# Host-side input layouts (x also transposed, column-blocked weights, one router array) and an opening in eighths and quarters, in a two-layer decoder trunk

**Profile.** One profiled execution on the slowest core, in us unless ns is written; L12 is line 12 of the kernel. 1 busy time (PEld: TensorE's weight loads), 2 busy tenths in 40 slices (PEclk: granted clock), 3 DMA queues, 4 the chain that ended last, 5 costly groups with the idle time before them and its releaser, 6 DMA issues.

```text
span 1088.5 us, 30531 instructions
## 1 busy us (share of the span) xinstructions
PE 819.8 (75%) x13955; PEld 640.7 (59%) x13956; DVE 321.6 (30%) x803; ACT 190.5 (17%) x364; POOL 10.3 (1%) x32
## 2 busy tenths in 40 slices
PE   8999996757667675776899998875767666676865
PEld 7887774545445454554699976654545444454643
DVE  5666531111111111111177644211111111111112
ACT  6565210000000000000163321100000000000002
POOL 3000000000000000000000000000000000000000
PEclk9999999898988889798899999989898888979889
DMA  9976999999999999999999599999999999999995
GB/s 341 414 261 252 402 426 428 429 428 428 429 428 429 428 429 428 429 428 425 413 387 407 220 376 427 428 429 428 429 428 429 428 429 426 431 427 430 426 425 232
DMA packets 47020, 438.58 MB, mean 403 GB/s; under 512 B 5600, under 2 KB 7164, under 8 KB 22140
## 3 DMA queue, kind: packets, MB, share of 16 engines
q1 hardware_dynamic: 44972, 436.54, 96.1%
q10 hardware_dynamic: 2000, 1.32, 0.4%
HBM read 436.80 MB, written 1.05 MB: 402 GB/s over the span
## 4 chain that ended last, share of the span: by engine, by line
DMA 63%; PE 29%; DVE 4%; issue 3%; ACT 1%; SPq 0%; ACTq 0%; DVEq 0%
DMA ring<-in_w_up 58%; PE psum L1419 8%; PE psum L1270 8%; PE psum L1301 4%; DMA ring<-in_w_down 3%; PE psum L1428 2%; PE psum L1285 2%; PE psum L1436 1%; PE psum L1448 1%; DMA ring<-in_even_w_in 1%; DVE ring_halves L771 1%; ACT ring_halves L529 0%; PE psum L1442 0%; PE psum L1234 0%; PE psum L1215 0%
## 5 line engine op out<-in xcount | busy, mean ns | idle before, releaser
L1419 PE MATMUL psum<-ring,m 128*32 128x128 f32 x7936 | 314.4, 324 | 228.4 <-DMA ring<-in_w_gate 106.4
L1419 PEld LDWEIGHTS psum<-ring,m 128*32 128x32 f32 x7936 | 273.6, 131 | 275.8 <-DMA ring<-in_w_up 109.7
L1121 DVE TENSOR_TENSOR m<-psum,m 128x128 f32<-128x128 f32 x64 | 18.6, 291 | 577.3 <-ACT m L674 577.1
L1428 PE MATMUL psum<-ring,m 128*32 128x256 f32 x1984 | 120.1, 380 | 14.0 <-DMA ring<-in_w_down 10.7
L674 ACT ACTIVATE m<-psum 128x128 f32<-128x128 f32 x64 | 17.8, 278 | 530.5 <-PE psum L1419 530.5
L1270 PE MATMUL psum<-scr_halves,ring_halves 128*128 128x256 f32 x768 | 106.3, 285 | 3.6 <-DVE ring_halves L771 3.6
L1270 PEld LDWEIGHTS psum<-scr_halves,ring_halves 128*128 128x128 f32 x768 | 100.6, 194 | 4.1 <-DVE ring_halves L771 4.0
L1428 PEld LDWEIGHTS psum<-ring,m 128*32 128x32 f32 x1984 | 65.6, 110 | 60.1 <-issue 18.3
L1436 PE MATMUL psum<-m 32*128 32x256 f32 x1056 | 82.4, 426 | 3.0 <-DVE m L1126 1.1
L771 DVE TENSOR_TENSOR ring_halves<-ring,ring_halves 128x2048 fp32r<-128x2048 f32 (+1 forms) x34 | 68.2, 2037 | 12.5 <-ACT ring_halves L529 12.5
L1448 PE MATMUL psum<-x,m 128*32 128x256 f32 x1024 | 69.4, 385 | 3.1 <-DVE m L1090 2.3
(11 more groups left out here) (194 smaller groups left out, 507.6 us busy)
## 6 DMA issues: line engine op xcount, KB each, us to landing
ring<-in_w_gate SPq DMA_DIRECT2D x62, 2048.0 KB, 40.5
ring<-in_w_up SPq DMA_DIRECT2D x62, 2048.0 KB, 40.7
ring<-in_w_down SPq DMA_DIRECT2D x60, 2048.0 KB, 41.1
ring<-in_odd_w_in SPq DMA_DIRECT2D x5, 2048.0 KB, 19.8
ring<-in_even_w_in SPq DMA_DIRECT2D x4, 2048.0 KB, 14.2
ring<-in_even_w_out SPq DMA_DIRECT2D x2, 2048.0 KB, 19.2
spare<-in_w_down SPq DMA_DIRECT2D x2, 2048.0 KB, 22.9
ring<-in_w_down SPq DMA_DIRECT2D x8, 512.0 KB, 36.2
```

Source lines behind the costliest of these rows:

```text
L1419: last = pe.matmul(GU[CAP * part:CAP * (part + 1), lo:lo + FP], block_of(k), w_of(k)[:, FP * part:FP * (part + 1)], start=k == 0, stop=k = ...
L1428: last = pe.matmul(YB[CAP * part:CAP * (part + 1), 0:DP], hhT[:, CAP * f:CAP * (f + 1)], w[:, f, DP * part:DP * (part + 1)], start=f == 0, ...
```

**Timings so far.**

- median of 3 runs: 1088.04 us (1086.84 to 1089.54)
- profiled execution: 1090.25 us, span 1088.5 us
- TensorE busy: 819.8 us, 75% of the span
- VectorE, ScalarE, GpSimd busy: 321.6, 190.5, 10.3 us
- mean DMA rate: 403 GB/s, 438.58 MB
- chain that ended last: DMA 63%, TensorE 29%, VectorE 4%, issue 3%
- granted TensorE clock, mean: 0.902

**Computes.**

```python
for l in range(2):
    h = rms_norm(x, norm_mix[l])
    if l == 0:
        u, v, q, k, vv = split(h @ even_w_in)            # 1024 x 2560, five blocks of 512
        mix = concat(spatial_gating(gelu(u), gelu(v), w_s, b_s, v_gain),
                     stick_breaking_attention(q, k, vv)) @ even_w_out
    else:
        mix = short_conv_mixer(h @ odd_w_in, odd_conv_w) @ odd_w_out   # odd_w_in 1024 x 3072
    x = x + mix
    t = rms_norm(x, norm_ffn[l])
    group = top1(softmax(t @ router_group)); experts = top2(router_expert logits of that group)
    x = x + sum_e combine[:, e] * ((silu(t @ w_gate[e]) * (t @ w_up[e])) @ w_down[e])
return rms_norm(x, norm_final)
```

**Patch.** The host now hands over x a second time, transposed; the mixers' weights in blocks that lie contiguous for each partition; the spatial mixing matrix transposed; the four norm gains, the 28 columns of taps and gains, and the two routers as one array each. In the kernel the transposed x and the first matrix are loaded, and split, in pieces of an eighth, an eighth and three quarters of the 1024 input rows, the second matrix in quarters; plain x follows after the second matrix's first quarter. TensorE no longer transposes x in the opening, nor the 28 rows, nor the spatial matrix. In the routing the logits are read where they lie in PSUM and the norm factor moves into the exponentials; ranks are counted from 1 instead of 0, which drops one operation, and the counts for experts over capacity have a signal of their own. The early load of one expert's up matrix is divided: its first half is placed ahead of two ring fills.

```diff
+APART = [L_EVEN, L_EVEN + 1, LAST_DOWN, L_ODD]
+QUARTERS = [range(2 * q, 2 * q + 2) for q in range(4)]
+HALVES = [range(HK * h, HK * (h + 1)) for h in range(2)]
+PIECES = [range(0, 1), range(1, 2)] + QUARTERS[1:]
+SPLIT = [L_EVEN + i for i in range(7)] + [L_ODD + i for i in range(8)]
+
+
+def pieces(n):
+
+    return {L_EVEN: PIECES, L_EVEN + 1: QUARTERS, L_ODD: QUARTERS}.get(n, HALVES)
...
-            def small_loads():
-                sp.dma_start(gains[:, 1:4:2, :], norm_ffn.rearrange("n (p k) -> p n k", k=K)).then_inc(smalls_loaded[1], 16)
-                sp.dma_start(rows[0:24, :], odd_conv_w[0].rearrange("c (j p) -> (c j) p", p=P)).then_inc(smalls_loaded[2], 16)
-                sp.dma_start(rows[24:28, :], gmlp_v_gain[0].rearrange("(j a) d -> j (a d)", a=2)).then_inc(smalls_loaded[3], 16)
-                for l in range(2):
-                    sp.dma_start(rgraw[:, l], router_group[l].rearrange("(p k) g -> p k g", k=K)).then_inc(smalls_loaded[5], 16)
-                    sp.dma_start(reraw[:, l], router_expert[l].rearrange("g (p k) e -> p g k e", k=K)).then_inc(smalls_loaded[6], 16)
-
-            for t in range(TT):
-                sp.dma_start(x[:, t, :], x_in[0, t * P:(t + 1) * P, :]).then_inc(x_loaded[t], 16)
-            for n, c in enumerate((2, 3, 4, 1, 0)):
-                if n == 0:
-                    load_quarters(L_EVEN, cols(even_w_in[0], c))
-                else:
-                    fill(L_EVEN + n, cols(even_w_in[0], c), wide(L_EVEN + n))
-                if n == 1:
-                    small_loads()
+            for i, ks in enumerate(PIECES):
+                ks = slice(ks.start, ks.stop)
+                sp.dma_start(x_raw[:, ks, :], x_turned_in[:, ks, :]).then_inc(first_landed[i] if i else x_piece_landed, 16)
+                load_piece(L_EVEN, even_w_in[2], i, first_landed)
+            for i in range(len(QUARTERS)):
+                load_piece(L_EVEN + 1, even_w_in[3], i, quarter_landed)
+                if i == 0:
+                    for t in range(TT):
+                        sp.dma_start(x[:, t, :], x_in[0, t * P:(t + 1) * P, :]).then_inc(x_loaded[t], 16)
+            fill(L_EVEN + 2, even_w_in[4], wide(L_EVEN + 2))
+            sp.dma_start(rw, router).then_inc(router_loaded, 16)
+            sp.dma_start(colsT[:, :], columns).then_inc(columns_loaded, 16)
+            for n, c in ((3, 1), (4, 0)):
+                fill(L_EVEN + n, even_w_in[c], wide(L_EVEN + n))
             for r in range(2):
-                fill(L_EVEN + 5 + r, outrows(even_w_out[0], r), tall(L_EVEN + 5 + r))
+                fill(L_EVEN + 5 + r, even_w_out[r], tall(L_EVEN + 5 + r))
             experts(0)
             for n, c in enumerate((2, 4, 0, 3, 5, 1)):
                 if n == 0:
                     sp.wait_ge(*used_up(L_ODD - RING))
-                    load_quarters(L_ODD, cols(odd_w_in[0], c))
+                    for i in range(len(QUARTERS)):
+                        load_piece(L_ODD, odd_w_in[c], i, first_landed)
...
                 act.wait_ge(act_step, steps[0])
 
-            act.dma_start(gains[:, 0:4:2, :], norm_mix.rearrange("n (p k) -> p n k", k=K)).then_inc(smalls_loaded[0], 16)
-            act.wait_ge(consts_ready, 1)
+            act.dma_start(gains, norm_gains).then_inc(gains_loaded, 16)
+            act.wait_ge(eps_ready, 1)
...
+                def raw_hi(i):
+                    act.wait_ge(*((first_landed[i], 32) if i else (x_piece_landed, 16)))
+                    for k in PIECES[i]:
+                        last = act.activation(hT_hi[:, k, :], x_raw[:, k, :], ACT.Copy, scale=gains[:, 0, k:k + 1])
+                    last.then_inc(hi_made, 1)
+
...
                 preload(ACT.Sqrt)
                 if n == 0:
-                    act.wait_ge(smalls_loaded[0], 16)
-                    for j in range(4):
-                        turned_hi(j)
-                        weight_hi(L, j)
+                    act.wait_ge(gains_loaded, 16)
+                    for i in range(len(PIECES)):
+                        raw_hi(i)
+                        weight_hi(L, i)
+                    weight_hi(L + 1, 0)
...
 
                 act.wait_ge(z_ready, NH)
-                act.dma_start(ws, gmlp_w_s[0].rearrange("g t s -> t g s")).then_inc(ws_loaded, 16)
+                act.dma_start(ws, gmlp_w_s).then_inc(ws_loaded, 16)
...
                 first(l, 1, 0)
                 first(l, 1, 1)
                 sp.wait_ge(*((even_lo, 6), (pb_ready, 4))[l])
-                load_early(l, 0)
+                load_early(l, 0, 0, 1)
                 first(l, 1, 2)
                 first(l, 2, 1)
+                load_early(l, 1, 0, 2)
                 first(l, 2, 0)
                 first(l, 2, 2)
-                load_early(l, 1)
+                load_early(l, 1, 1, 2)
                 with sp.Fori(1, TURNS) as b:
                     for i in range(TRI):
                         expert(l, b, i)
...
+                def raw_lo(i):
+                    dve.wait_ge(hi_made, i + 1)
+                    for k in PIECES[i]:
+                        last = dve.scalar_tensor_tensor(out=hT_lo[0][:, k, :], in0=x_raw[:, k, :], scalar=gains[:, 0, k:k + 1],
+                                                        in1=hT_hi[:, k, :].bitcast(F32), op0=ALU.mult, op1=ALU.subtract)
+                    last.then_inc(lo_made, 1)
+
                 def turned_lo(j):
...
                 if n == 0:
-                    dve.wait_ge(smalls_loaded[0], 16)
-                    for j in range(4):
-                        turned_lo(j)
-                        weight_lo(L, j)
+                    dve.wait_ge(gains_loaded, 16)
+                    for i in range(len(PIECES)):
+                        raw_lo(i)
+                        weight_lo(L, i)
+                    weight_lo(L + 1, 0)
+                    dve.wait_ge(consts_ready, 1)
...
-                dve.wait_ge(ws_turned, 1)
+                dve.wait_ge(ws_loaded, 16)
                 for j in range(2):
-                    dve.tensor_tensor(ws[:, 4 * j:4 * j + 4, :], bank[6 + j][:, :].rearrange("p (g t) -> p g t", g=4),
+                    dve.tensor_tensor(ws[:, 4 * j:4 * j + 4, :], ws[:, 4 * j:4 * j + 4, :],
                                       upto[:, :].unsqueeze(1).to_broadcast([P, 4, P]), ALU.mult).then_inc(ws_ready, 1)
                 lows(4)
...
-                    dve.wait_ge(rstd_ready, TT * l + t + 1)
-                    link(dve.tensor_scalar(lg[:, t, :], bank[4 + t][:, 0:G + NE], rstd[:, t:t + 1], None, ALU.mult))
-                    link(dve.tensor_reduce(gmax[:, t:t + 1], lg[:, t, 0:G], AX_X, ALU.max))
-                    link(dve.scalar_tensor_tensor(out=gs[:, t, :], in0=lg[:, t, 0:G], scalar=gmax[:, t:t + 1],
+                    raw = bank[4 + t]
+                    link(dve.tensor_reduce(gmax[:, t:t + 1], raw[:, 0:G], AX_X, ALU.max))
+                    link(dve.scalar_tensor_tensor(out=gs[:, t, :], in0=raw[:, 0:G], scalar=gmax[:, t:t + 1],
                                                   in1=rank32[:, 0:G], op0=ALU.is_equal, op1=ALU.mult))
...
-                dve.tensor_scalar(gneg, gmax, -1.0, None, ALU.mult)
-                dve.tensor_scalar(eneg, top8[:, :, 0:1].rearrange("p t o -> p (t o)"), -1.0, None,
-                                  ALU.mult).then_inc(tops_ready, 1)
+                dve.wait_ge(rstd_ready, TT * (l + 1))
+                dve.tensor_copy(lg, psum[:, 4:4 + TT, 0:G])
+                dve.scalar_tensor_tensor(out=gneg, in0=gmax, scalar=-1.0, in1=rstd[:, :], op0=ALU.mult, op1=ALU.mult)
+                dve.scalar_tensor_tensor(out=eneg, in0=top8[:, :, 0:1].rearrange("p t o -> p (t o)"), scalar=-1.0,
+                                         in1=rstd[:, :], op0=ALU.mult, op1=ALU.mult).then_inc(tops_ready, 1)
...
-                link(dve.scalar_tensor_tensor(out=rk, in0=bank[5][:, 0:TT * NE].rearrange("p (t e) -> p t e", t=TT),
+                link(dve.scalar_tensor_tensor(out=pos3, in0=XB[:, RANKS:RANKS + TT * NE].rearrange("p (t e) -> p t e", t=TT),
                                               scalar=1.0, in1=chosen, op0=ALU.add, op1=ALU.mult))
-                link(dve.tensor_scalar(pos3, rk, -1.0, None, ALU.add))
...
 
@@ -1057,12 +1075,16 @@
                 link(dve.tensor_tensor(cw[:, :].rearrange("p (t e) -> p t e", t=TT)[:, :, 0:NE], ex,
                                        den.unsqueeze(2).to_broadcast([P, TT, NE]), ALU.mult))
 
-            def more_blocks(l):
+            def over_capacity(l):
 
                 limits = count[:, CAP:CAP * MAX_MORE + 1:CAP]
-                counts = bank[5][:, TT * NE:TT * NE + NE]
+                counts = BB[:, 0:NE]
+                dve.wait_ge(counts_ready, l + 1)
                 link(dve.tensor_tensor(over, counts.unsqueeze(2).to_broadcast([P, NE, MAX_MORE]),
                                        limits.unsqueeze(1).to_broadcast([P, NE, MAX_MORE]), ALU.is_gt))
+
+            def more_blocks(l):
+
...
                 first = is_first(n)
```

(125 more changed lines are left out.)

136 lines of the change are left out of this document (61 added, 75 removed).

**Forecast.** Bound by layer 0's mixer pacing ring slots, then by the expert weight stream from 145.5 us. Gains of 5.4 (opening) + 0.7 + 0.9 (routing, early half) = 7.0 us gave 1081.0 us, range 1077.5 to 1085.0 us.

**Effect.** The kernel needs nearly the same time, 0.23% less.

| | before | after |
|---|---|---|
| median, 20 runs each | 1088.45 us | 1086.01 us |
| ratio, 95% interval | | 0.9977 (0.9970 to 0.9984), 2.5 us less (1.7 to 3.3) |
| profiled execution, its span | 1090.25, 1088.5 us | 1086.43, 1084.3 us |
| weights, mean DMA rate | 438.58 MB, 403 GB/s | 439.62 MB, 405 GB/s |
| TensorE, VectorE busy | 819.8, 321.6 us | 814.4, 321.6 us |

The profiled execution of before was 1.8 us above its median, that of after 0.4 us: the pair of traces shows 3.8 us where the medians show 2.4.

What follows compares the result with a forecast made beforehand.

Steps and rivals of the forecast that it cites:

- the end of k at 31.8 us: Opening: the second matrix's products end near 31.8 instead of 37.2 us, and the later mixer follows as a block, 5.4 us sooner.
- Four quarters: Opening, first matrix: each quarter costs VectorE 1.23 + 0.87 us, 8.4 us for four; its products end near 17.5 us.
- the forecast 5.5: Opening: with the loads in pieces, TensorE's first product starts near 5.5 us instead of 9.95 us.
- The extra megabyte: Load queue: transposed x, about 2.6 us of transfer, fits into idle time such as 75 to 80 us, queues 5% busy.
- the strongest way to the other side: Up to 85 us: late queue and ScalarE's and VectorE's splits return the opening's gain; 1088 us stays; within 0.3%: chance 0.08.
- 13.3 us as the price of k: Opening: the second matrix's 96 products take 13.3 us, as in the profile before, after half a microsecond for norm scales.
- The routing: Routing in each layer: three operations fewer, about 0.2 us added, so 0.5 us sooner, worth it once or twice.
- The early half: Queue after the mixers: the up matrix's half ahead of two blocked fills uses idle time, perhaps 0.5 us in each layer.

**Why the prediction was wrong.**

The measured gain is 2.5 us (1.7 to 3.3), and 7.0 us was forecast, with 3.0 us as the least of the range.

**The main cause of what was measured.** The new opening ended the second matrix's (k's) products at 35.07 instead of 37.17 us, so layer 0's mixer started its attention scores 2.1 us sooner (35.93 instead of 38.03 us), and its output projection ended 2.1 us sooner (109.3 instead of 111.4 us). Such a shift reaches the end: with filler products ahead of k that took 2.0 us, the program took 2.6 us more (give or take about 1.7), which gave the whole gain back; and in the profiles of that kernel and of the changed one layer 0's mixer ended 3.9 us apart, layer 1's, 530 us later, 3.8 us. The 2.1 us stand in one pair of profiles, each of which lost 1.7 us to a stretch at half clock. With the clock full in both, the scores started at 36.29 us with the old opening and at 34.87 us with the new one (there with its pieces laid out densely), 1.4 us apart. A share comes from the routing: with the new routing and the divided early load alone the kernel took 1.3 us less (0.1 to 2.6), and with the early load put back the changed kernel lost nothing. The difference to the whole, about 1.2 us with an uncertainty of about 1.5, is what the opening and the layouts are worth in the medians, where the forecast had 5.4 us.

**The step that failed: the end of k at 31.8 us, and with it a mixer 5.4 us sooner.** It failed twice. First, k's products ended at 35.07 us, 3.3 us after the forecast. (The forecast's own terms, 17.5 us for the first matrix's end, half a microsecond and 13.3 us, add up to 31.3.) The first matrix's products ended at 23.11 instead of 17.5 us, and k's then took 11.5 us instead of the 13.3 taken for them.

Second, the prediction took k's products as the only thing that ends the opening and left out the third matrix (the attention's values). VectorE's program splits that matrix before it takes k out of PSUM; before, it had ended the split at 31.6 us and waited 5.0 us for k, so it showed nowhere in the chain. After, the matrix landed at 26.7 instead of 25.1 us and the split ended at 33.15 us, so with the taking of k behind it the scores could not start before 34.5 us, 3.5 us sooner than before. Even k's end at 31.8 us would have brought the scores 3.5 us and not 5.4. In the changed kernel's own profile k was still the last to come, and the scores started at 35.93 us. In the one profile of the new opening with the clock full throughout, TensorE was done with k at 33.3 us and the split set the start of the scores, at 34.87 us.

This was tested. With 32 of k's 96 products left out, 3.84 us of TensorE's work, TensorE stood idle for 5.7 us, and the scores started only 0.4 us sooner (the third matrix happened to land 1.0 us later in that profile). With VectorE's order changed as well they started 4.1 us sooner, at 31.87 us; then the third matrix's products had to wait for the split until 36.18 us.

**Why the first matrix was late.** Four quarters were paced by VectorE at 2.1 us each, as if their data were always there. The first product did start at 4.9 us, a little sooner than the forecast 5.5. But TensorE then waited 0.9 and 2.8 us for the second and the third piece: the third landed at 9.55 us and its products began at 12.72 us. The queues moved 270 GB/s from 4 to 8 us, where before had 382 with fewer and larger transfers. And between landing and product lie two splits on ScalarE and one on VectorE, 3.1 us that a rate of 2.1 us for each quarter doesn't show. Another 1.75 us went to a stretch at half clock. That reading HBM in rows at a distance of 8 or 16 KB slows the landing was tried and is not the cause: with each piece a dense block the third landed at 9.26 us, and 222 GB/s were moved from 4 to 8 us. (That kernel took 4.2 us less than before, and 1.7 us, give or take 1.7, less than with the pieces in rows. Its profile shows no faster landing but a full clock; whether the layout has a part in that is open.) The Trainium skill lists slow row distances for copies between tensors in HBM (DMA: Bandwidth & Descriptors, in Latency and other measured facts), the smallest of them 512 KiB; a distance of 16 KB is far from these, and the dense run agrees. What does hold the rate down in the first 10 us, the pieces' size or their number, stays open.

**The extra megabyte did not fit into idle time for the third matrix.** The prediction let it lie in the queue's idle stretches, the deepest at 75 to 80 us. But the megabyte of transposed x is issued ahead of the third matrix in the same queue (by 5.2 us, the matrix at 9.8 us), where the transfers keep the engines busy (a DMA share of 0.99 from 2 us to its landing). That matrix landed 1.5 us later; in the six profiles of the new opening it landed at 26.4 to 28.3 us, against 25.1 and 25.2 us in the two of the old one. Up to 10 us the queues moved less than before (226 against 292 GB/s), from 10 to 16 us more (418 against 385), and the dip to 238 GB/s from 16 to 18 us, where the small loads lay in several pieces, is gone; no run takes the megabyte alone, so its share of the 1.5 us is argued. The prediction's sentence on the strongest way to the other side named these things, the queue late by a megabyte and the splits on ScalarE and VectorE, as what would give the opening's gain back; they cap it at 3.5 us in the profile and do not take all of it.

**The clock was left out.** k's 96 products take 11.5 us at full clock. In the trace of before they took 13.26 us, since the granted clock was 0.65 from 26 to 30 us, behind a wait of 1.75 us; a kernel with before's opening and the new routing had the same wait, kept the full clock and took 11.78 us. The changed kernel has such a stretch too (0.50 from 14 to 16 us, behind 2.8 us of waiting), which cost 1.75 us of the first matrix's 72 products. The forecast took 13.3 us as the price of k and had no stretch at half clock; these two errors nearly cancel. They also mean that a single pair of traces places the opening no better than by 1.7 us. The Trainium skill says that the same kernel reaches the full clock after another number of products from run to run (TensorE: Matmul & The Clock Gate, Part 1); these profiles agree that the moment of a change varies.

**The routing was about right, while the clock is full.** Forecast were 0.5 us in each layer, worth it once or twice. From the mixer's end to the first gather it took 9.1 instead of 9.9 us in seven of fourteen places (two layers in seven profiled kernels with the new routing). In six places the clock was at half for 3 to 4 us, and it took 10.0 us, nothing less than before; in layer 1 of the changed kernel it was at half from 645 to 651 us, and the gather came 11.6 us behind the mixer's end. There TensorE's router products and transposes stand in the chain in place of VectorE's small operations. Whether the old routing would lose as much at half clock isn't shown, as its clock was full both times.

**The early half brought nothing that was seen.** It was put at 0.5 us in each layer for filling idle time of the queue. With the half matrix alone put back to its old place nothing changed (2.5 us below before with it and without it, give or take 1.3; layer 1's mixer ended 0.1 us apart). The likely reason, argued and not tested by itself: the queue is busy from the mixer's end until the first experts free their slots (419 to 423 GB/s from 105 to 120 us), so a transfer that goes earlier leaves it dry sooner, and it then waits for the same slots.

**Not settled.** How the gain divides between opening, layouts and routing is known only to about 1.5 us. The kernel with k's products left out took 1.0 us less than the changed one although its layer 0 mixer ended 1.1 us later in the profiled execution. In that execution its first gather in layer 1 came 0.9 us sooner, since the changed kernel's long stretch at half clock lies there; the intervals of the two times overlap, and one profile of each can't explain more.

**What to carry to other kernels.**

When an opening is cut into pieces, follow each engine's program order past the stage that is sped up: an operation that waited 5 us for the old critical one hides the next limit, here the split of the next matrix, and what it waits for, here a landing that the change itself put off. Price a piece by its latency through all engines, landing included (3.1 us of splits behind a landing, here), and not by the rate of the busiest one. An extra transfer costs what stands behind it in the queue at that place, whatever idle time the queue has later.

**What the runs showed of the hardware.**

After a short wait TensorE's granted clock (full is 2.4 GHz, half 1.2 GHz) fell to half for a few microseconds in some executions and not in others. Behind a wait of 1.7 us in the old opening it did in one of two profiles. In the new opening it did behind four of the six waits of 2.1 to 3.2 us (not behind one of 2.5 and one of 2.9 us) and behind none of the five of 1.6 to 1.8 us, all of them ahead of the first matrix's pieces. Such a stretch among the first matrix's or k's products cost 1.7 us in four profiles and 2.8 us in a fifth; the whole change moved the mixer by 2.1 us. Work on TensorE that leaves it idle sooner can thus pay for the idleness a second time: with k's products cut, the clock fell 2 us into a wait of 5.7 us, and the 16 score instructions behind it took 2.93 us instead of 1.58 us. The clock also fell, for 6 us, with TensorE recorded as busy for over 5 us before: at 645 us of the changed kernel, behind the router's products.

In the first 10 us of the new opening ten loads of 128, 256 and 512 KB on one queue moved 270 GB/s from 4 to 8 us (222 to 261 in the other profiles), where the old opening's six loads of 512 KB and one of 2 MB moved 382.
